# Weights stored in DRAM by load block, and squares one tile ahead in the opening of a decoder layer

**Profile.** How to read it: one execution, slowest core, us unless ns; L and a number is a source line. 1 busy time by engine, 2 the same in 40 slices (tenths; PEclk the granted TensorE clock), 3 DMA queues, 4 the chain that set the end, 5 groups by cost and what they waited for, 6 DMA issues and landing times.

```text
span 4251.0 us, 52556 instructions; the slowest of 8 cores (4197.5 to 4251.0 us)
## 1 busy us (share of the span) xinstructions
PE 3764.9 (89%) x19984; PEld 1838.7 (43%) x20360; DVE 1195.1 (28%) x1572; ACT 816.4 (19%) x1498; POOL 569.8 (13%) x722
## 2 busy tenths in 40 slices
PE   4899998898989995688555699999999999999998
PEld 2444444565654442234222344444444444444343
DVE  3433212444442221356188201010010100000233
ACT  4511111333441111122145100000000000000111
POOL 1001222000001221000001121112121121000000
PEclk9889999999999997899778899999999999999999
DMA  7125765313115778533424466555544543889654
GB/s 174 60 37 70 130 93 66 31 16 31 16 21 85 115 118 151 136 139 129 79 89 179 73 84 85 60 59 60 59 51 58 59 60 59 234 207 245 214 216 164
DMA packets 449015, 426.11 MB, mean 100 GB/s; under 512 B 341632, under 2 KB 399488, under 8 KB 427008
## 3 DMA queue, kind: packets, MB, share of 16 engines
q0 software_dynamic: 413584, 239.11, 37.4%
q1 hardware_dynamic: 35184, 183.62, 13.8%
HBM read 445.75 MB, written 109.05 MB: 131 GB/s over the span
## 4 chain that ended last, share of the span: by engine, by line
PE 77%; DVE 8%; DMA 8%; issue 4%; ACT 1%; POOL 1%; SPq 0%; another core or an unknown queue 0%; DVEq 0%; POOLq 0%; ACTq 0%
PE ps L229 73%; PE ps L226 3%; DVE st L1167 1%; DVE st L245 1%; DMA wslot<-MG 1%; DMA RA<-w_tm 1%; DVE nb L257 1%; DMA itile<-pos 1%; ACT nb L242 1%; DMA xt<-x 1%; DVE yt L255 1%; DMA wslot<-w_cq 1%; DVE RA L245 1%; DMA MA<-st 1%; POOL sm L245 1%
## 5 line engine op out<-in xcount | busy, mean ns | idle before, releaser
L229 PE MATMUL ps<-RB,wslot 128*128 128x512 bf16 x7161 | 1604.5, 381 | 71.9 <-DMA wslot<-w_cq 31.2
L229 PE MATMUL ps<-RA,wslot 128*128 128x512 bf16 x4531 | 1066.6, 388 | 93.6 <-DMA wslot<-MG 44.2
L229 PEld LDWEIGHTS ps<-RB,wslot 128*128 128x128 bf16 x7312 | 717.6, 98 | 934.9 <-issue 80.5
L229 PEld LDWEIGHTS ps<-RA,wslot 128*128 128x128 bf16 x4634 | 457.2, 99 | 643.3 <-issue 152.0
L242 ACT ACTIVATE st<-ps 128x512 f32<-128x512 f32 x336 | 200.5, 597 | 1799.8 <-PE ps L229 1735.8
L245 DVE TENSOR_TENSOR stb<-st,ps 128x512 bf16<-128x512 f32 x176 | 121.0, 687 | 1115.0 <-PE ps L229 1115.0
L242 ACT ACTIVATE stb<-ps 128x512 bf16<-128x512 f32 (+2 forms) x400 | 227.8, 573 | 473.0 <-PE ps L229 312.4
L271 POOL DMA_DIRECT2D HIDT<-stb x176 | 133.8, 760 | 1002.5 <-DVE stb L245 1002.5
L229 PE MATMUL ps<-RB,RA 128*128 128x512 bf16 (+1 forms) x1117 | 230.1, 366 | 29.6 <-ACT yt L242 10.8
L245 DVE TENSOR_TENSOR st<-st,ps 128x512 f32<-128x512 f32 x128 | 87.8, 687 | 468.7 <-ACT st L242 436.5
L232 PE MATMUL ps<-identb,nb 128*128 128x128 bf16 x800 | 70.0, 258 | 156.5 <-ACT nb L242 144.5
(11 more groups left out here) (136 smaller groups left out, 2573.4 us busy)
## 6 DMA issues: line engine op xcount, KB each, us to landing
xt<-x SPq DMA_DIRECT2D x32, 1024.0 KB, 6.1
H<-xt POOLq DMA_DIRECT2D x24, 1024.0 KB, 4.5
xt<-H SPq DMA_DIRECT2D x24, 1024.0 KB, 8.0
wslot<-w_in POOLq DMA_DIRECT2D x47, 512.0 KB, 9.6
wslot<-w_fg POOLq DMA_DIRECT2D x44, 512.0 KB, 8.9
wslot<-w_fu POOLq DMA_DIRECT2D x44, 512.0 KB, 10.7
HIDT<-stb POOLq DMA_DIRECT2D x176, 128.0 KB, 2.6
RA<-HIDT SPq DMA_DIRECT2D x16, 1408.0 KB, 8.4
```

The source lines that it names most:

```text
L229: self.S.add("pe", lambda e: e.matmul(out, lhsT, rhs, start=start, stop=stop), reads, writes)
```

**Old kernel.**

| | before |
|---|---|
| time, median of 3 runs | 4225.85 us (4225.58 to 4644.07) |
| the profiled execution's own time | 4252.57 us |
| its span, slowest core | 4251.0 us (cores 4197.5 to 4251.0) |
| PE / DVE / ACT / POOL busy | 89% / 28% / 19% / 13% |
| mean granted TensorE clock of that core | 0.949 |
| PE busy and granted clock, 50 to 100 us | 28.39 us, 0.80 |
| PE busy and granted clock, 200 to 260 us | 59.56 us, 0.81 |
| DMA packets, and those under 512 B | 449015, 341632 |
| constants and w_sp issued by SyncE in the opening | 38 to 56 us |
| longest pause for an x tile in the chain of the opening | 17.84 us, from 56.23 us |
| x loads, issue to landing: min / median / max | 5.7 / 6.8 / 17.8 us |

**Reference program.**

```python
# x (8, 2048, 2048) f32; D_MODEL = 2048, GMLP_WIDTH = 1024, FFN_HIDDEN = 5632
n = rms_norm(h, tm_pre_g)
u, v, q, k, v_att, g_a, g_b = split(n @ w_in)          # 9216 columns
v = layer_norm(gelu(v), ln_v_g, ln_v_b)
y_a = chunked_spatial_gating(gelu(u), v, w_spatial, b_spatial) @ w_branch_a
y_b = moba_attention(rope(q), rope(k), v_att) @ w_branch_b
y = (sigmoid(g_a) * y_a + sigmoid(g_b) * y_b) @ w_tm_out
h = h + rms_norm(y, tm_post_g)
n, mem_n = rms_norm(h, ca_pre_g), rms_norm(mem, mem_norm_g)
h = h + rms_norm(cross_attention(n, mem_n, w_ca_q, w_ca_kv, w_ca_out), ca_post_g)
n = rms_norm(h, ffn_pre_g)
h = h + rms_norm((silu(n @ w_gate) * (n @ w_up)) @ w_down, ffn_post_g)
```

**Change tried.** Every weight is stored as the sequence of blocks that the kernel loads, each block with the 128 partitions outermost, so that a partition's part of a block is one contiguous run: 16 KB for a 2 x 128-column block, where it was 512 B or 1 KB for each of 16 rows. Loads that had two DMAs for one slot have one. The arithmetic is the same. In the opening the square of the next tile is issued ahead of the present tile's scaling for the first four tiles (two of these squares on VectorE), and right behind it later. Of the constants only the two that the transposed w_sp needs are loaded there; the others follow at the end of that stage, and the causal mask is 128 columns wide where it was 2048. The transposes of w_sp come four half-tiles later.

```diff
-    w_in = B.dram_in("w_in", [D, 9216], F32)
+    w_u = B.dram_in("w_u", [4, 128, 2 * 16 * 128], F32)
+    w_v = B.dram_in("w_v", [2, 128, 16 * 512], F32)
...
+    w_tm = B.dram_in("w_tm", [4, 128, 16 * 512], F32)
+    w_cq = B.dram_in("w_cq", [2, 128, 2 * 16 * 128], F32)
...
+    w_fgu = B.dram_in("w_fgu", [HC, 128, 2 * 16 * 128], F32)
...
+    def load_tri():
+        B.dma("sp", identf[:], c_identf, dtri, [], [btri])
+        B.dma("sp", tri[:], c_tri, dtri, [], [btri])
+
     def load_consts():
-        for (dst, src) in ((identf[:], c_identf), (tri[:], c_tri), (onesb[:], c_onesb),
-                           (cm[:].rearrange("p a b -> p (a b)"), c_cm),
+        for (dst, src) in ((onesb[:], c_onesb), (cm[:, 0, 0:128], c_cm),
...
+    def wload(src, n):
         i = slot_i[0] % NSLOT
         slot_i[0] += 1
...
+        B.dma("pool", slots[i][:, 0:n], src, dslot[i], [], [bslot[i]])
+        return slots[i], bslot[i]
...
-    def p0_norm(tt):
+    def p0_sq(tt, dve=False):
         i = tt % 2
         n, nbuf, _ = nb.next()
         s, sbf, _ = sm.next()
-        B.act(n[:], xt.t[i][:], AF.Square, [xt.b[i]], [nbuf, sbf], accum=s[:, 0:1])
-        r, rb = rstd_of(s[:, 0:1], sbf, 1, D)
+        if dve:
+            B.stt(n[:], xt.t[i][:], 1.0, xt.t[i][:], ALU.mult, ALU.mult, [xt.b[i]], [nbuf, sbf], accum=s[:, 0:1])
+        else:
+            B.act(n[:], xt.t[i][:], AF.Square, [xt.b[i]], [nbuf, sbf], accum=s[:, 0:1])
+        xs[tt] = (n, nbuf, rstd_of(s[:, 0:1], sbf, 1, D))
+
+    def p0_id(tt):
+        i = tt % 2
+        n, nbuf, (r, rb) = xs[tt]
         B.act(n[:], xt.t[i][:], AF.Identity, [xt.b[i], rb], [nbuf], scale=r)
         if tt + 2 < NT:
             p0_load(tt + 2)
-        xs[tt] = (n, nbuf)
...
+    p0_sq(0)
     for tt in range(4):
-        p0_norm(tt)
+        p0_sq(tt + 1, dve=tt % 2 == 0)
+        p0_id(tt)
         p0_tr(tt)
     load_gtab(lnv)
-    load_consts()
+    load_tri()
...
             if i_ % 2 == 0:
-                p0_norm(nt_)
+                p0_id(nt_)
+                if nt_ + 1 < NT:
+                    p0_sq(nt_ + 1)
...
-        if i_ == 7:
+        if i_ == 11:
...
+    load_consts()
     B.dma("sp", gtab[:, 0:1024], b_sp.partition_broadcast(128), dconst, [], [bgt])
...
-        cast_load(dstv, w_fd, i * 1408, 1408, cb * 512, 512, B.dsem("wd%d_%d" % (cb, i)), fb(g, i * 5632, 5632))
+        cast_load(R[:, i * 5632:(i + 1) * 5632], w_fd[cb, :, i * 5632:(i + 1) * 5632], B.dsem("wd%d_%d" % (cb, i)),
+                  fb(g, i * 5632, 5632))
```

More of the change, by code:

```diff
@@ L294, in _program @@
     pos = B.dram_in("pos", [1, SEQ], I32)
-    w_in = B.dram_in("w_in", [D, 9216], F32)
+    w_u = B.dram_in("w_u", [4, 128, 2 * 16 * 128], F32)
+    w_v = B.dram_in("w_v", [2, 128, 16 * 512], F32)
+    w_qk = B.dram_in("w_qk", [8, 128, 2 * 16 * 128], F32)
+    w_va = B.dram_in("w_va", [8, 128, 16 * 128], F32)
     w_sp = B.dram_in("w_sp", [8, 128, 128], F32)
     b_sp = B.dram_in("b_sp", [1, 1024], F32)
[L298 to L306, removed]
+    w_a = B.dram_in("w_a", [16, 128, 24 * 128], F32)
+    w_b = B.dram_in("w_b", [16, 128, 24 * 128], F32)
+    w_tm = B.dram_in("w_tm", [4, 128, 16 * 512], F32)
+    w_cq = B.dram_in("w_cq", [2, 128, 2 * 16 * 128], F32)
+    w_ck = B.dram_in("w_ck", [2, 128, 2 * 16 * 128], F32)
+    w_cv = B.dram_in("w_cv", [2, 128, 16 * 256], F32)
+    w_co = B.dram_in("w_co", [128, 4 * 2048], F32)
+    w_fgu = B.dram_in("w_fgu", [HC, 128, 2 * 16 * 128], F32)
+    w_fd = B.dram_in("w_fd", [4, 128, HC * 512], F32)
     gains = B.dram_in("gains", [3, D], F32)
@@ L313, in _program @@
     c_tri = B.dram_in("c_tri", [128, 128], F32)
-    c_cm = B.dram_in("c_cm", [128, 4 * 512], BF16)
+    c_cm = B.dram_in("c_cm", [128, 128], BF16)
     c_eall = B.dram_in("c_eall", [128, 8 * 128], BF16)
@@ L388, in _program @@
     B.dma("sp", gcols[:].rearrange("p a b -> p (a b)"), gcols_d, did, [], [bid])
+    btri = Buf("tri")
+    dtri = B.dsem("tri")
+    def load_tri():
+        B.dma("sp", identf[:], c_identf, dtri, [], [btri])
+        B.dma("sp", tri[:], c_tri, dtri, [], [btri])
     def load_consts():
-        for (dst, src) in ((identf[:], c_identf), (tri[:], c_tri), (onesb[:], c_onesb),
-                           (cm[:].rearrange("p a b -> p (a b)"), c_cm),
+        for (dst, src) in ((onesb[:], c_onesb), (cm[:, 0, 0:128], c_cm),
                            (eall[:].rearrange("p a b -> p (a b)"), c_eall),
@@ L436, in _program, with wsub, cast_load @@
     bwsp = Buf("wspT")
[L438 to L445, removed]
+    def wload(src, n):
         i = slot_i[0] % NSLOT
         slot_i[0] += 1
[L448 to L457, removed]
+        B.dma("pool", slots[i][:, 0:n], src, dslot[i], [], [bslot[i]])
+        return slots[i], bslot[i]
+    def wsub(t, off, nk, n=128):
+        return t[:, off:off + nk * n].rearrange("p (k n) -> p k n", k=nk)
+    def cast_load(dst_ap, src, dsem, wbufs):
         B.dma("pool", dst_ap, src, dsem, [], wbufs)
@@ L559, in _program @@
     WV0 = 8 * 2048
-    WV3 = RB[:, WV0:WV0 + 16384].rearrange("p (k n) -> p k n", k=KC)
     yh = [(yt.t[0][:, i * 1024:(i + 1) * 1024], Buf("yh%d" % i)) for i in range(2)]
@@ L578, in p0_norm @@
             p0_load(tt + 2)
-        xs[tt] = (n, nbuf)
     def p0_tr(tt):
-        n, nbuf = xs.pop(tt)
+        n, nbuf, _ = xs.pop(tt)
         transpose_out(n, nbuf, 0, RA, gRA, 0, 2048, tt * 128)
@@ L589, in p1a_mm @@
             B.mm(p[:], RA[:, kc * 2048 + tt * 128: kc * 2048 + tt * 128 + 128],
-                 RB[:, WV0 + kc * 1024 + hf * 512: WV0 + kc * 1024 + hf * 512 + 512],
+                 RB[:, WV0 + hf * 8192 + kc * 512: WV0 + hf * 8192 + kc * 512 + 512],
                  kc == 0, kc == KC - 1,
-                 [gRA[kc][tt]] + fb(gRB, WV0 + kc * 1024 + hf * 512, 512), [pb])
+                 [gRA[kc][tt]] + fb(gRB, WV0 + hf * 8192 + kc * 512, 512), [pb])
     def p1a_epi(tt):
@@ L614, in _program @@
         for kh in range(2):
[L615 to L618, removed]
+            o_ = hf * 8192 + kh * 4096
+            cast_load(RB[:, WV0 + o_:WV0 + o_ + 4096], w_v[hf, :, kh * 4096:(kh + 1) * 4096],
+                      B.dsem("wv%d%d" % (hf, kh)), fb(gRB, WV0 + o_, 4096))
+    wu_pre = wload(w_u[0], 4096)
+    p0_sq(0)
     for tt in range(4):
-        p0_norm(tt)
+        p0_sq(tt + 1, dve=tt % 2 == 0)
+        p0_id(tt)
         p0_tr(tt)
     load_gtab(lnv)
-    load_consts()
+    load_tri()
     wl = [(st32.t[1], st32.b[1], st32.d[1]), (st32.t[2], st32.b[2], st32.d[2])]
@@ L645, in _program @@
                 for j in range(4):
-                    B.tr(p[:, j * 128:(j + 1) * 128], t_[:, j * 128:(j + 1) * 128], identf[:], [tb_, bconst], [pb])
+                    B.tr(p[:, j * 128:(j + 1) * 128], t_[:, j * 128:(j + 1) * 128], identf[:], [tb_, btri], [pb])
                 B.tt(wspT[:, half * 4:half * 4 + 4, :], p[:].rearrange("p (g t) -> p g t", g=4),
-                     tri[:].unsqueeze(1).to_broadcast([128, 4, 128]), ALU.mult, [pb, bconst], [bwsp])
+                     tri[:].unsqueeze(1).to_broadcast([128, 4, 128]), ALU.mult, [pb, btri], [bwsp])
     B.S.add("dve", lambda e: e.memset(yt.t[0][:, 0:1], 0.0), [], [yh[0][1], yh[1][1], yt.b[0]])
+    load_consts()
     B.dma("sp", gtab[:, 0:1024], b_sp.partition_broadcast(128), dconst, [], [bgt])
@@ L659, in wu_load @@
     def wu_load(blk):
-        return wload([(w_in, 0, D, blk * 256, 256)])
+        return wload(w_u[blk], 4096)
     nw = wu_pre
     for blk in range(4):
-        (wv_,), wb_ = nw
+        wv_, wb_ = nw
         if blk + 1 < 4:
@@ L670, in _program @@
                 for kc in range(KC):
-                    B.mm(pu[:], wv_[:, kc, jj * 128:(jj + 1) * 128], RA[:, kc * 2048 + tg * TG: kc * 2048 + (tg + 1) * TG],
+                    B.mm(pu[:], wv_[:, jj * 2048 + kc * 128: jj * 2048 + (kc + 1) * 128], RA[:, kc * 2048 + tg * TG: kc * 2048 + (tg + 1) * TG],
                          kc == 0, kc == KC - 1, [wb_] + gRA[kc][tg * 4:tg * 4 + 4], [pub])
@@ L692, in _program @@
     dvh = [B.dsem("vw0"), B.dsem("vw1"), B.dsem("vw2")]
-    def w_src(c0):
-        return w_in[:, c0:c0 + 128].rearrange("(k p) n -> p k n", p=128)
     def load_head_qk(h):
@@ L700, in load_head_qk @@
         wk_ = t[:, 2048:4096].rearrange("p (k n) -> p k n", k=KC)
-        B.dma("pool", wq_, w_src(2048 + h * 128), td, [], [tb])
-        B.dma("pool", wk_, w_src(3072 + h * 128), td, [], [tb])
+        B.dma("pool", t[:, 0:4096], w_qk[h], td, [], [tb])
         hw[h] = (wq_, wk_, tb)
@@ L714, in load_head_v, with branch_ld, branch @@
         v = ap.rearrange("p (k n) -> p k n", k=KC)
-        B.dma("pool", v, w_src(4096 + h * 128), sem, [], wb)
+        B.dma("pool", ap, w_va[h], sem, [], wb)
         hw[h] = hw[h] + (v, rb)
-    def branch_ld(Wbr, gate_c0, j):
-        return wload([(w_in, 0, D, gate_c0 + j * 128, 128), (Wbr, 0, GW, j * 128, 128)])
-    def branch(Wbr, gate_c0, act_off, second, preloaded=None, tail_hook=None, interleave=None):
+    def branch_ld(Wbr, j):
```

(78 more changed lines are left out.)

**After the run.** New time over old: 0.988, so faster.

| | before | after |
|---|---|---|
| time, median of 4 runs | 4225.72 us | 4177.74 us |
| ratio, 95% interval | | 0.988 (0.9858 to 0.9903) |
| profiled execution's own time | 4252.57 us | 4177.45 us |
| its span, slowest core | 4251.0 us | 4175.9 us |

The change takes 48 us, 1.2%, off the kernel. Some executions of most kernels here, up to 4872.56 us long, fell in a slower state in which the cores of a die showed a lower clock; ratios and intervals leave them out, and no median of this document moves by 2 us with them.

What follows compares the result with a forecast made beforehand. The prediction took the matrix engine, busy for 89% of the span, as the bound, with gains only in its pauses. It summed 25 + 10 + 5 + 7 + 15 + 3 = 65 us off 4225.85, about 4161 us, range 4110 to 4200.

Steps and rivals of the forecast that it cites:

- Squares: Opening: with the square done one tile ahead, some 25 us of the remaining 33 us of transposes' waits go.
- Constants: Opening: constants stand ahead of the next x tile, waited for 17.8 us; loading most of them later saves 10 us.
- Turns: Between stages: long runs save 5 us on the first w_fu block, 7 on w_ckv, 15 on w_tm and w_cq.
- Most weight blocks land well before they are needed: Whole kernel: loading these faster gains nothing; only the opening and the turns, where the matrix engine stands still, can pay.
- The strongest way to a slower kernel: Opening: the last ten x loads land in 17.8 us, not the median 6.8, adding 55 us, about 4281 us.
- The clock, 3 us: The w_tm stretch: the granted clock, 0.61 there, may give back some 3 us once the pauses shrink.

**Why the prediction was right, and where its sum was off.**

The forecast was 4161 us, in a range of 4110 to 4200; 4177.74 was measured, 48 us gained where 65 were summed. **The main cause is twofold, in nearly equal halves: the squares moved ahead gave 24 us when they alone were changed (4225.79 to 4201.61), and the new layout gave 27 us when it alone was changed (4225.79 to 4198.97).** Together they gave 48 us. The forecast's total came near in part by luck: its sum left out the largest part of the layout's gain and counted about as much at the turns that did not come.

- *Squares, 25 us off the 33 us in which transposes waited for ScalarE.* Right in mechanism, and with the squares alone moved ahead the kernel gained 24 us. But of the 33 us only what came after 80 us went, 15 to 21 us by core, and it went wholly. In the first 80 us the x tiles set the pace and nothing was gained: the waits there grew from 32.1 to 40.4 us, so that the whole row fell only from 48.8 to 40.4. The rest came from the clock, which the sum did not count here: from 100 to 150 us TensorE had a granted clock of 0.87 to 0.97 with pauses between tiles, and 1.00 (2.4 GHz) on every core without them. So the near hit of this term is partly luck.
- *Constants, 10 us off the pause for an x tile behind them.* The mechanism holds, the size does not. Moving the constants on top of the squares lets that load start 10.8 us sooner, but it then takes 17.74 us and not 11.74 to land: the opening is 4.7 us shorter, the time 2.5 us, which these runs can't tell from nothing.
- *Turns, 5 + 7 + 15 us for the first feed-forward block, w_ckv, w_tm with w_cq.* The first two came near (3.3 and 8.0 us off their waits in the traces). The third, 15 us, is the term that was sized wrong: the wait for w_cq lost 3.3 us, and the 39.6 us that left the wait for w_tm came back as 41.6 us more of waiting for the activations (MG) that are multiplied with it. The w_tm stretch moves 218 GB/s and not 203, so the last block lands hardly sooner (64 us after issue and not 68, both on core 2), and the stretch is as full as before (a DMA share of 1.01). When the first two loads of MG were moved ahead, the wait turned into 31.0 us for w_tm again. Between kernels with the old and the new layout, the stage of the memory's keys and the merge differs by about 7 us, and that of cross-attention, up to the first feed-forward store, by about 6: 13 us where 27 were summed.
- *Most weight blocks land well before they are needed, so a faster load of them is worth nothing.* This is the step that failed. TensorE waited only 2.3 us for the q, k and v blocks of attention themselves. But at the end of the gMLP branch they stand in GpSimd's queue ahead of stores: one store took 28.2 us to land, ScalarE waited 20.3 us for its buffer and TensorE 9.2 us behind it. With the blocks in long runs these are 18.1, 9.2 and 2.2 us. When only these blocks were put back into rows, that stage was 11.8 us longer (339.9 us and not 328.1), and the kernel took 4187.76 us, 10 more, a difference in time that these runs do not resolve. So the largest part of the layout's gain, 12 of 27 us, was not in the sum, and it made good, by luck, most of what w_tm and the constants fell short of.
- *The strongest way to a slower kernel: faster weight loads crowd the x loads.* It happened, at 6 to 8 us and not at 55: the first x tile landed after 13.60 us, and with only the v columns of the opening put back into rows, after 7.44 us; the opening was 6.4 us shorter and the kernel took 4169.59 us, 8 less, which these runs do not resolve either. It cost only the first tiles, since after about 80 us TensorE no longer waits for x at all.
- *The clock, 3 us.* Not shown either way at the w_tm stretch: there the granted clock is 0.50 (1.2 GHz) in the pause after the change, in which TensorE does nothing. Where the clock did rise is the opening, as said above.

**What to carry to other kernels.**

Before a faster load is called worthless because its data are early, look at what stands behind it on its queue: here stores and their buffers gained more than any load that the matrix engine waited for. Where the DMA engines are full in either layout and move nearly the same (203 and 218 GB/s for w_tm here), a new layout saves little, and the wait may only change its name; compare the length of the stage, not the row of the wait. Long runs can hold up a load issued beside them (the first x tile, 13.60 us for 7.44), so weigh them at the start of a kernel, where the first tile sets the pace.

**What the runs showed of the hardware.**

- Weight loads on GpSimd's queue hold up an x tile on SyncE's more when their runs are long: with w_v in 2 KB runs the first x tile landed in 7.44 us, with long runs in 13.60, for the same bytes. The Trainium skill (page "DMA: Bandwidth & Descriptors", section "Queues, rings and completion order") says that each DMA engine takes turns between queues packet by packet and drains a whole packet first; the two numbers agree with that, but do not show it alone, since GpSimd also issues the four w_v loads in 2.28 us with long runs and in 3.68 us with 2 KB runs.
- In the profiled execution of before, core 4 was granted a clock of 0.81 from 200 to 250 us while TensorE was busy for 49.65 of the 50 us; on core 2 it was 1.00 in the same stretch, with TensorE busy for 49.68 us. Core 5 had 0.81 as well, the other six 1.00. Its cause was not tested.
